# Hybrid decoder layer on eight cores: triangular masks of the attention tiles as GpSimd products instead of TensorE matmuls

## The chip, the cores and the metric

The kernel runs on all 8 cores of one Trainium2 chip. Each core computes two of the sixteen sequences, with no exchange between cores. The metric is the device time of the slowest core in microseconds (us), as the median of several runs. PE is TensorE, ACT ScalarE, DVE VectorE, POOL GpSimd, SP the engine that issues most DMAs.

## The reference

One decoder layer over x of shape (16, 2048, 1024). Two head groups read one combined projection of rmsnorm(x). Group A has 8 query heads in 2 key/value groups with three branches: compressed blocks, selected blocks and a sliding window. Group B is a retention with 4 heads. The mixed heads go through an output projection and a feed-forward network with squared relu. The change touches the masks of the selected and the window branch:

```python
    def sel_block(args):
        ...
        mask = (kpos <= tc[None, None, :, None, None])[:, :, None]
        p = masked_softmax(s.reshape(B, G, R, SEL_BLOCK, n_keys),
                           mask.reshape(B, G, 1, SEL_BLOCK, n_keys))
...
    diff = tq[:, :, None] - kpos[:, None, :]
    wmask = (diff >= 0) & (diff < WINDOW) & (kpos[:, None, :] >= 0)
    p_w = masked_softmax(s_w, wmask)
```

A key after the query is masked in both branches, and in the window branch (256 wide) a key 256 or more positions back too. With blocks of 128 keys by 128 queries, the first gives a triangle where key block and query block are the same, the second the opposite triangle two blocks behind.

## The kernel before, in words

A core works through 8 chunks of 512 positions (n = 0 to 7, four per sequence; ci = n mod 4). Weights come in items of 1 MB through five slots of SBUF (WS). For chunks 0 and 1 they are loaded and converted by DMAs that POOL issues (w_in, w_out, w_up, w_down, lines 1743 to 1760); SP writes each once to a cache in HBM, and reads it from there afterwards. In POOL's queue such a load waits for the last matmul on the slot's old weights and for the old weights' write to the cache.

**The order of work.** All five engines run one plan in the same order. `plan_order` merges seven streams of steps (attention, retention, feed-forward and output projection, norms, projections, compression, values) with a rough clock of each engine, the class `Clocks`: at every point it takes the open step with the lowest rank, which is its due time plus a penalty for the stall that it would cause. What a step costs in `Clocks` thus decides the order of the whole program. The feed-forward of chunk n-1 and the projections of chunk n+1 run between the steps of the attention of chunk n.

**The attention.** For each chunk, group g (2), branch (c compressed, w window, s selected) and head r (4), the keys are cut into pieces of up to 512 score columns (`pieces_of`): one for c, three for w, and 3, 7, 11 or 15 for s, by ci. In all there are 832 pieces in a core's program (64 c, 192 w, 576 s), and 384 of them hold a triangle: the three of w, and the last three of s. A piece goes through three steps. "score" on PE multiplies keys by queries into one of three PSUM banks (ring S, line 1028). Then, also on PE, a matmul of the identity with `tri` adds 0 or -30000 to each 128x128 triangle: line 1036 for the causal one, line 1040 for the window's far edge. ACT takes the exponential of the bank into one of five bf16 tiles PT (line 1340), which also frees the bank. "pv" on PE multiplies the tile, 128 columns at a time as stationary operand, by the values (line 1068, 65 moving columns: 64 values and a one for the sum). DVE then normalizes a head's branch (lines 1585 to 1614). `attention_steps` puts a piece's "pv" two scores behind its score (`flush(2)`); at the end of the w branch (`flush(0)`) what is pending is emptied, and a transpose of the selection mask (line 1087) follows.

**POOL** squares the relu of the feed-forward (line 1827, 256 times), does two of the steps of the retention gate (lines 1804 and 1812, 32 times each) and converts the retention state (line 1819, 32 times). The ACT engine writes the relu into one of two tiles and waits for POOL to have read the tile before.

## Time and profile before

| | before |
|---|---|
| median of 3 runs | 2076.28 us (2073.76 to 2077.57) |
| the profiled execution, its own time | 2074.63 us |
| its span on the slowest core (core 2) | 2072.9 us |
| spans of the eight cores | 2053.6 to 2072.9 us |
| PE busy with matmuls | 1821.6 us, 88% of the span |
| DVE, ACT, POOL busy | 54%, 50%, 21% |
| granted TensorE clock, mean of core 2 | 0.965 |

"Busy" of PE is the union of its matmuls' times. Matmuls are pipelined, so the time of a single one (219 ns for a 128-column one) is its latency; what one costs in a stream is the distance between the starts of two. The clock has two levels; 1.00 is 2.4 GHz, and a stretch at 0.5 ran at 1.2 GHz.

### The profile page before, as it was taken

What the parts mean: (1) busy time and instruction counts of PE and PEld (TensorE: products, weight loads), DVE (VectorE), ACT (ScalarE), POOL (GpSimd) and SP (SyncE); (2) the same over time, 40 slices, a digit from 0 to 9 for tenths busy, and PEclk for the clock granted to TensorE, in tenths of its full rate; (3) what the DMA queues carried; (4) which work ended last, traced back from release to release, by engine and by line L of the source; (5) the groups of instructions that cost most, each with busy time, mean ns of one, the idle gap of its engine ahead of it and who ended that gap; (6) DMA issues with size and microseconds to landing.
All of it is one profiled execution on the core that took longest, in us unless ns stands there. A gap on an engine that the chain in (4) does not pass through costs nothing.

```text
span 2072.9 us, 44743 instructions; the slowest of 8 cores (2053.6 to 2072.9 us)
## 1 busy us (share of the span) xinstructions
PE 1821.6 (88%) x13530; PEld 984.1 (47%) x13776; DVE 1118.7 (54%) x2649; ACT 1035.6 (50%) x2113; POOL 441.9 (21%) x421
## 2 busy tenths in 40 slices
PE   3657778988899999999979898999989998999799
PEld 2334335544554555545445455444555455555344
DVE  5458646675747356563466557474566626342322
ACT  3346535636653656646444356445565465555211
POOL 2130142222021321113112230123112230221122
PEclk9779999999999999999999999999999999999999
DMA  9996598958331444324443353424543235233442
GB/s 155 134 206 121 129 204 196 224 122 254 117 149 62 164 166 163 123 82 149 151 152 143 109 180 136 171 81 164 175 153 124 102 127 179 83 103 103 163 144 100
DMA packets 90466, 298.56 MB, mean 144 GB/s; under 512 B 10464, under 2 KB 50432, under 8 KB 65536
## 3 DMA queue, kind: packets, MB, share of 16 engines
q1 hardware_dynamic: 45648, 259.77, 36.0%
q0 software_dynamic: 44592, 35.93, 13.2%
q8 instruction: 124, 2.03, 0.4%
q14 instruction: 102, 0.84, 0.1%
HBM read 288.03 MB, written 43.57 MB: 160 GB/s over the span
## 4 chain that ended last, share of the span: by engine, by line
PE 68%; DVE 13%; issue 9%; ACT 4%; DMA 4%; POOL 1%; DVEq 1%; ACTq 0%; SPq 0%; POOLq 0%; another core or an unknown queue 0%
PE pb L1164 19%; PE pb L1180 19%; PE pb L1028 6%; PE pb L903 5%; PE pb L1147 5%; PE pb L958 4%; PE pb L1068 4%; DMA sb_xr<-x 3%; PE pb L885 1%; ACT sb_PT L1340 1%; DVE sb_rw L1454 1%; DVE sb_rw L1462 1%; ACT sb_rows L1214 1%; PE pb L1036 1%; DVE sb_rows L1429 1%
## 5 line engine op out<-in xcount | busy, mean ns | idle before, releaser
L1340 ACT ACTIVATE sb_PT<-pb 128x512 bf16<-128x512 f32 (+2 forms) x832 | 438.3, 577 | 234.0 <-PE pb L1068 154.6
L1180 PE MATMUL pb<-sb_WS,sb_actT 128*128 128x512 bf16 x1982 | 466.9, 381 | 23.5 <-DVE sb_rw L1454 6.5
L1164 PE MATMUL pb<-sb_T8h,sb_WS 128*128 128x512 bf16 x1990 | 465.9, 381 | 16.7 <-DVE sb_T8h L1440 6.7
L1827 POOL TENSOR_TENSOR sb_actT<-sb_relu_t 128x512 bf16<-128x512 f32 x256 | 274.9, 1077 | 669.9 <-ACT sb_relu_t L1374 669.1
L1721 DVE TENSOR_TENSOR sb_xh<-sb_xh,pb 128x512 f32<-128x512 f32 x256 | 174.6, 684 | 348.0 <-PE pb L1180 347.3
L1164 PEld LDWEIGHTS pb<-sb_T8h,sb_WS 128*128 128x128 bf16 x2048 | 195.4, 98 | 235.2 <-issue 22.4
L1180 PEld LDWEIGHTS pb<-sb_WS,sb_actT 128*128 128x128 bf16 x2048 | 193.8, 98 | 237.0 <-issue 31.0
L1374 ACT ACTIVATE sb_relu_t<-pb 128x512 f32<-128x512 f32 x256 | 152.2, 598 | 287.5 <-PE pb L1164 269.6
L903 PE MATMUL pb<-sb_T8x,sb_WS 128*128 128x512 bf16 x686 | 173.3, 396 | 30.7 <-DMA sb_WS<-w_in 19.1
L1028 PE MATMUL pb<-sb_QT,sb_ksT 128*128 128x512 bf16 (+3 forms) x595 | 189.3, 350 | 8.4 <-ACT sb_QT L1349 4.2
L1068 PE MATMUL pb<-sb_vs_aug,sb_PT 128*128 128x65 bf16 x2176 | 160.5, 194 | 22.0 <-ACT sb_PT L1340 17.5
L1068 PEld LDWEIGHTS pb<-sb_vs_aug,sb_PT 128*128 128x128 bf16 x2176 | 128.0, 98 | 101.5 <-issue 36.0
L1819 POOL CAST sb_state_bf<-sb_state 128x256 bf16<-128x256 f32 x32 | 12.9, 402 | 552.4 <-DVE sb_state L1666 533.2
L1147 PE MATMUL pb<-sb_WS,sb_mT 128*128 128x512 bf16 x494 | 116.5, 387 | 11.6 <-ACT sb_mT L1229 4.6
L958 PE MATMUL pb<-sb_WS,sb_T8x 128*128 128x512 bf16 x499 | 119.5, 383 | 6.8 <-ACT sb_xw L1315 1.9
L903 PEld LDWEIGHTS pb<-sb_T8x,sb_WS 128*128 128x128 bf16 x704 | 68.0, 101 | 111.7 <-issue 45.0
L885 PE MATMUL pb<-sb_ident,sb_rows 128*128 128x128 bf16 x512 | 45.7, 242 | 62.9 <-DVE sb_rows L1429 55.2
L1036 PE MATMUL pb<-sb_tri,sb_ident 128*128 128x128 bf16 x512 | 96.7, 223 | 2.6 <-ACT sb_QT L1349 2.4
L1589 DVE RECIPROCAL sb_rdi<-pb 128x4 f32<-128x4 f32 x128 | 22.5, 176 | 126.9 <-PE pb L1068 125.6
L1454 DVE TENSOR_TENSOR sb_rw<-pb,sb_sin 128x512 f32<-128x512 f32 x88 | 60.1, 683 | 55.5 <-PE pb L932 34.7
L1147 PEld LDWEIGHTS pb<-sb_WS,sb_mT 128*128 128x128 bf16 x512 | 49.4, 99 | 67.9 <-issue 16.3
L1240 ACT ACTIVATE sb_sqb<-pb 128x512 bf16<-128x512 f32 x56 | 33.4, 597 | 93.6 <-PE pb L903 92.6
(181 smaller groups left out, 2527.6 us busy)
## 6 DMA issues: line engine op xcount, KB each, us to landing
sb_WS<-wcache SPq DMA_DIRECT2D x168, 1024.0 KB, 5.4
sb_xr<-x SPq DMA_DIRECT2D x56, 512.0 KB, 4.8
wcache<-sb_WS SPq DMA_DIRECT2D x25, 1024.0 KB, 10.3
out<-sb_xh SPq DMA_DIRECT2D x32, 512.0 KB, 3.7
sb_WS<-w_in POOLq DMA_DIRECT2D x10, 1024.0 KB, 16.9
sb_WS<-w_up POOLq DMA_DIRECT2D x8, 1024.0 KB, 14.2
sb_WS<-w_down POOLq DMA_DIRECT2D x8, 1024.0 KB, 15.4
sb_WS<-wcache SPq DMA_DIRECT2D x6, 560.0 KB, 3.9
```

The lines of the kernel that those rows point to most:

```text
L903: mm = pe.matmul(bank[b], w[:, kc, TCOL[name]:TCOL[name] + 128], T8["x"][:, kc, :], start=kc == 0, stop=kc == 7, skip_group_check=True)
L958: mm = pe.matmul(bank[b], T8["x"][:, kc, t * 128:(t + 1) * 128], w[:, kc, :], start=kc == 0, stop=kc == 7, skip_group_check=True)
L1028: mm = pe.matmul(bank[b][:, col:col + hi - lo], kmat[:, g, at_ * 128:(at_ + 1) * 128], q[:, lo:hi], start=i == 0, stop=stage == "c", skip_ ...
L1036: mm = pe.matmul(bank[b][:, c0:c0 + 128], ident, tri[:, 0, :], start=False, stop=True, skip_group_check=True)
L1068: mm = pe.matmul(o3[:, qs, :], pt[:, c0:c0 + 128], v, start=opening, stop=last, skip_group_check=True)
L1147: mm = pe.matmul(bank[b], mT[t % 2][:, kc, :], w[:, kc, :], start=kc == 0, stop=kc == 7, skip_group_check=True)
L1164: mm = pe.matmul(bank[b], w[:, kc, fs * 128:(fs + 1) * 128], T8["h"][:, kc, :], start=kc == 0, stop=kc == 7, skip_group_check=True)
L1180: mm = pe.matmul(bank[b], actT[:, i, t * 128:(t + 1) * 128], w[:, i, :], start=i == 0, stop=i == 7, skip_group_check=True)
L1340: act.activation(PT[slot][:, lo:hi], bank[b][:, lo:hi], AF.Exp, scale=0.125).then_inc(*up("act_exp"))
L1374: act.activation(relu_t[fs % 2], bank[b], AF.Relu).then_inc(*up("act_up"))
L1721: dve.tensor_tensor(dst, dst, bank[b], ALU.add).then_inc(*up("dve_res"))
L1827: pool.tensor_tensor(actT[:, i, :], relu_t[fs % 2], relu_t[fs % 2], ALU.mult).then_inc(*up("pool_up"))
```

## The change

The matmuls of lines 1036 and 1040 go. `tri` now holds ones and zeros, the two triangles in the other order, and POOL multiplies the exponentials in PT by them in place, after ACT and before "pv". Neighbouring triangles of a tile are taken in one instruction (`edges_of`): 288 products of 128 columns and 224 of 256 columns, on 384 tiles. "pv" of such a piece now waits for POOL (semaphore pool_mask) instead of ACT; the PSUM bank is still freed by ACT. "pv" stands three scores behind its score instead of two, and there are six tiles PT instead of five. The rings of PSUM banks stay as they were. The planner's costs change with it: no time for masks on PE, 0.1 + 0.27 us per triangle on POOL.

```diff
-    c["c_trile"] = np.where(k <= q, 0.0, NEG).astype(np.float32)
-    c["c_trigt"] = np.where(k > q, 0.0, NEG).astype(np.float32)
+    c["c_trile"] = np.where(k <= q, 1.0, 0.0).astype(np.float32)
+    c["c_trigt"] = np.where(k > q, 1.0, 0.0).astype(np.float32)
...
-NPT = 5
+NPT = 6
...
+def edges_of(stage, ci, k):
+
+    if stage == "c":
+        return []
+    kind_at = {}
+    for kt, lo, hi, col in pieces_of(stage, ci)[k]:
+        dg = kt - 4 * ci
+        if dg >= 0:
+            kind_at[col + dg * 128 - lo] = 1
+        if stage == "w" and dg + 2 <= 3:
+            kind_at[col + (dg + 2) * 128 - lo] = 0
+    runs = []
+    for c0 in sorted(kind_at):
+        if runs and len(runs[-1][1]) == 1 and runs[-1][0] + 128 == c0 and (runs[-1][1][0], kind_at[c0]) != (1, 0):
+            runs[-1] = runs[-1][0], runs[-1][1] + (kind_at[c0],)
+        else:
+            runs.append((c0, (kind_at[c0],)))
+    return runs
...
-                    flush(2)
+                    flush(3)
...
-            done = self.run("pe", width / 2400 + 0.055 * masks, self.get(*b), *ready)
+            done = self.run("pe", width / 2400, self.get(*b), *ready)
...
+            for c0, kinds in edges_of(stage, n % NCH_FULL, k):
+                done = self.run("pool", 0.1 + 0.27 * len(kinds), done)
             self.put(done, "exp", *st[1:])
...
-                    if stage != "c":
-                        for kt, lo, hi, col in ps:
-                            dg = kt - 4 * ci
-                            if dg >= 0:
-                                c0 = col + dg * 128 - lo
-                                mm = pe.matmul(bank[b][:, c0:c0 + 128], ident, tri[:, 0, :], start=False, stop=True,
-                                               skip_group_check=True)
-                            if stage == "w" and dg + 2 <= 3:
-                                c0 = col + (dg + 2) * 128 - lo
-                                mm = pe.matmul(bank[b][:, c0:c0 + 128], ident, tri[:, 1, :], start=False, stop=True,
-                                               skip_group_check=True)
...
+                elif kind == "score" and edges_of(st[4], st[1] % NCH, st[5]):
+                    _, n, g, r, stage, k = st
+                    pt = PT[tok["PT", st[1:]]]
+                    if "masks" not in tok:
+                        pool.wait_ge(*tok["const", 0])
+                        tok["masks"] = True
+                    pool.wait_ge(*tok["exp", st[1:]])
+                    for c0, kinds in edges_of(stage, n % NCH, k):
+                        cut = pt[:, c0:c0 + 128 * len(kinds)].rearrange("p (a q) -> p a q", q=128)
+                        if kinds == (1, 1):
+                            keep = tri[:, 1:2, :].broadcast_to([128, 2, 128])
+                        else:
+                            keep = tri[:, kinds[0]:kinds[0] + len(kinds), :]
+                        a = pool.tensor_tensor(cut, cut, keep, ALU.mult)
+                    a.then_inc(*up("pool_mask"))
+                    tok["exp", st[1:]] = at("pool_mask")
```

The diff moves line numbers by up to 23 (line 1028 becomes 1046, 1068 becomes 1075, 1827 becomes 1850), and with the planner's costs the order of the whole program. Three places show it.

PE's queue in chunk 0, group 0, the window branch of the last two heads (kwT: window keys; vw_aug: window values; tri with ident: the masks). Before:

```order
L1028 MATMUL pb<-sb_QT,sb_kwT 128x256
L1036 MATMUL pb<-sb_tri,sb_ident 128x128
L1068 MATMUL pb<-sb_vw_aug,sb_PT 128x65 x4
L1028 MATMUL pb<-sb_QT,sb_kwT 128x384
L1028 MATMUL pb<-sb_QT,sb_kwT 128x128
L1036 MATMUL pb<-sb_tri,sb_ident 128x128
L1040 MATMUL pb<-sb_tri,sb_ident 128x128
L1036 MATMUL pb<-sb_tri,sb_ident 128x128
L1068 MATMUL pb<-sb_vw_aug,sb_PT 128x65 x3
L1028 MATMUL pb<-sb_QT,sb_kwT 128x384
L1036 MATMUL pb<-sb_tri,sb_ident 128x128
L1040 MATMUL pb<-sb_tri,sb_ident 128x128
```

The same place after the change, to the end of the branch:

```order
L1046 MATMUL pb<-sb_QT,sb_kwT 128x256
L1075 MATMUL pb<-sb_vw_aug,sb_PT 128x65 x2
L1046 MATMUL pb<-sb_QT,sb_kwT 128x384
L1046 MATMUL pb<-sb_QT,sb_kwT 128x128
L1075 MATMUL pb<-sb_vw_aug,sb_PT 128x65 x4
L1046 MATMUL pb<-sb_QT,sb_kwT 128x384
L1107 MATMUL pb<-sb_ident,sb_rkT 128x128 x2
L1075 MATMUL pb<-sb_vw_aug,sb_PT 128x65 x3
L1046 MATMUL pb<-sb_QT,sb_kwT 128x256
L1075 MATMUL pb<-sb_vw_aug,sb_PT 128x65 x2
L1114 MATMUL pb<-sb_rqx,sb_rkT 128x128 x4
L1075 MATMUL pb<-sb_vw_aug,sb_PT 128x65 x9
```

The masks between scores and value products are gone, each value product belongs to the piece three scores back, and at the end (last row) the products of the last three pieces, nine matmuls, follow one another.

POOL's queue in chunk 1, where the first window tiles are masked (actT: squared relu; WS from w_up, w_down: weight loads). Before:

```order
L1757 DMA sb_WS<-w_up 128x8x512
L1804 TENSOR_SCALAR sb_ge<-sb_ge 128x512
L1812 TENSOR_TENSOR sb_rgw<-sb_xw,sb_ge 128x512
L1760 DMA sb_WS<-w_down 128x8x512
L1827 TENSOR_TENSOR sb_actT<-sb_relu_t 128x512 x4
L1760 DMA sb_WS<-w_down 128x8x512
```

After:

```order
L1764 DMA sb_WS<-w_up 128x8x512
L1827 TENSOR_SCALAR sb_ge<-sb_ge 128x512
L1835 TENSOR_TENSOR sb_rgw<-sb_xw,sb_ge 128x512
L1767 DMA sb_WS<-w_down 128x8x512
L1821 TENSOR_TENSOR sb_PT<-sb_PT,sb_tri 128x256
L1821 TENSOR_TENSOR sb_PT<-sb_PT,sb_tri 128x128
L1821 TENSOR_TENSOR sb_PT<-sb_PT,sb_tri 128x256
L1850 TENSOR_TENSOR sb_actT<-sb_relu_t 128x512 x4
L1767 DMA sb_WS<-w_down 128x8x512
```

Three products stand directly behind a weight load, and ahead of four squares.

POOL's queue in the middle of the program, around the last gate steps of chunk 3, after the change:

```order
L1821 TENSOR_TENSOR sb_PT<-sb_PT,sb_tri 128x128
L1821 TENSOR_TENSOR sb_PT<-sb_PT,sb_tri 128x256
L1821 TENSOR_TENSOR sb_PT<-sb_PT,sb_tri 128x128
L1827 TENSOR_SCALAR sb_ge<-sb_ge 128x512
L1835 TENSOR_TENSOR sb_rgw<-sb_xw,sb_ge 128x512
L1827 TENSOR_SCALAR sb_ge<-sb_ge 128x512
L1835 TENSOR_TENSOR sb_rgw<-sb_xw,sb_ge 128x512
L1850 TENSOR_TENSOR sb_actT<-sb_relu_t 128x512
L1821 TENSOR_TENSOR sb_PT<-sb_PT,sb_tri 128x128
L1850 TENSOR_TENSOR sb_actT<-sb_relu_t 128x512
```

Between two products on tiles stand up to five long operations of the gate and the feed-forward. All of them stood in POOL's queue before; the products are new among them.

## Rows read from the trace of the kernel before

**Rows 1.** The page: busy time of each engine, and the chain by engine and line.

```profile
PE 1821.6 (88%) x13530; PEld 984.1 (47%) x13776; DVE 1118.7 (54%) x2649; ACT 1035.6 (50%) x2113; POOL 441.9 (21%) x421
...
PE 68%; DVE 13%; issue 9%; ACT 4%; DMA 4%; POOL 1%; DVEq 1%; ACTq 0%; SPq 0%; POOLq 0%; another core or an unknown queue 0%
PE pb L1164 19%; PE pb L1180 19%; PE pb L1028 6%; PE pb L903 5%; PE pb L1147 5%; PE pb L958 4%; PE pb L1068 4%; DMA sb_xr<-x 3%; PE pb L885 1%; ACT sb_PT L1340 1%; DVE sb_rw L1454 1%; DVE sb_rw L1462 1%; ACT sb_rows L1214 1%; PE pb L1036 1%; DVE sb_rows L1429 1%
```

**Rows 2.** A stretch of 100 us: busy time and count by engine, granted clock, DMA.

```profile
100.00:200.00 100.00, 65.11 (x605) 41.21 (x611) 70.76 (x214) 54.16 (x125) 20.95 (x21) 0.80 0.76 157
```

**Rows 3.** PE's waits: waiter, line waited for, us in total, times, longest.

```profile
PE pb L1068 <- ACT sb_PT L1340: 22.3, 33, 3.9
...
PE pb L1028 <- ACT sb_PT L1340: 6.8, 6, 3.5
```

**Rows 4.** Groups by line and shape: the mask matmuls.

```profile
L1036 PE MATMUL pb<-sb_tri,sb_ident 128*128 128x128 bf16 x512 | 96.7, 223 | 2.6 <-ACT sb_QT L1349 2.4
L1040 PE MATMUL pb<-sb_tri,sb_ident 128*128 128x128 bf16 x224 | 44.6, 222 | 0.0
```

**Rows 5.** PE in order of time at 1258 us, clock 1.00: value products, a score, three masks.

```profile
1258.04 0.29 PE L1068 MATMUL pb<-sb_vw_aug,sb_PT 128*128 128x65 bf16 x4
1258.16 0.38 PE L1028 MATMUL pb<-sb_QT,sb_kwT 128*128 128x384 bf16 x2
1258.38 0.22 PE L1036 MATMUL pb<-sb_tri,sb_ident 128*128 128x128 bf16 x1
...
1258.55 0.81 PE L903 MATMUL pb<-sb_T8x,sb_WS 128*128 128x512 bf16 x3
```

**Rows 6.** In order of time at 319 us, half clock: three masks; then a handoff from ACT to POOL and back.

```profile
319.31 0.31 PE L1040 MATMUL pb<-sb_tri,sb_ident 128*128 128x128 bf16 x1
...
319.63 3.89 PE L1164 MATMUL pb<-sb_T8h,sb_WS 128*128 128x512 bf16 x16
...
321.94 0.60 ACT L1374 ACTIVATE sb_relu_t<-pb 128x512 f32<-128x512 f32 x1 [1.36 <-PE pb L1164]
322.76 1.03 POOL L1827 TENSOR_TENSOR sb_actT<-sb_relu_t 128x512 bf16<-128x512 f32 x1 [12.27 <-ACT sb_relu_t L1374]
...
323.95 0.60 ACT L1374 ACTIVATE sb_relu_t<-pb 128x512 f32<-128x512 f32 x1 [1.41 <-POOL sb_actT L1827]
```

**Rows 7.** Groups by line and shape: POOL's operations.

```profile
L1827 POOL TENSOR_TENSOR sb_actT<-sb_relu_t 128x512 bf16<-128x512 f32 x256 | 274.9, 1077 | 669.9 <-ACT sb_relu_t L1374 669.1
L1804 POOL TENSOR_SCALAR sb_ge<-sb_ge 128x512 f32<-128x512 f32 x32 | 62.2, 1943 | 48.2 <-ACT sb_ge L1311 46.5
L1812 POOL TENSOR_TENSOR sb_rgw<-sb_xw,sb_ge 128x512 bf16<-128x512 f32 x32 | 41.7, 1303 | 151.0 <-ACT sb_ge L1322 126.2 <-DVE sb_ysb L1684 14.4 <-DVE sb_mrow L1691 9.3
L1819 POOL CAST sb_state_bf<-sb_state 128x256 bf16<-128x256 f32 x32 | 12.9, 402 | 552.4 <-DVE sb_state L1666 533.2 <-DVE sb_state L1663 12.9 <-PE pb L945 6.3
```

**Rows 8.** POOL in order of time: its smallest instruction, at the start of the program.

```profile
0.53 0.10 POOL L669 MEMSET const-float32-1.0<- 128x1 f32 x1
```

**Rows 9.** The relu squares by themselves: shortest, median and longest in ns.

```profile
L1827 POOL TENSOR_TENSOR sb_actT<-sb_relu_t x256: 1029/1041/1592, 268.3 to 2055.7; 128x512 bf16<-128x512 f32 x128
```

**Rows 10.** In order of time at 403 us: DVE and POOL, both reading SBUF.

```profile
403.06 0.69 DVE L1691 TENSOR_TENSOR sb_mrow<-sb_ysb,sb_rgw 128x512 bf16<-128x512 f32 x1 [0.24 <-DVE sb_ysb L1684]
...
403.07 1.58 POOL L1827 TENSOR_TENSOR sb_actT<-sb_relu_t 128x512 bf16<-128x512 f32 x1 [1.75 <-ACT sb_relu_t L1374]
...
403.67 1.53 DVE L1452 TENSOR_TENSOR sb_ru<-sb_qnb,sb_cos 128x512 f32<-128x512 bf16 x1
```

**Rows 11.** Groups by line and shape: first and last of nine DVE products of two SBUF tensors.

```profile
L1452 DVE TENSOR_TENSOR sb_ru<-sb_qnb,sb_cos 128x512 f32<-128x512 bf16 x88 | 63.4, 721 | 27.5 <-ACT sb_qnb L1244 25.6
...
L1489 DVE TENSOR_TENSOR sb_kcw<-sb_rw,sb_rs 64x256 bf16<-64x256 f32 x32 | 19.1, 597 | 1.7 <-DVE sb_rw L1462 1.2 <-ACT sb_rs L1258 0.2
```

**Rows 12.** In order of time at 300 us: POOL behind a cache write, PE at the same time.

```profile
309.53 0.95 POOL L1760 DMA_DIRECT2D sb_WS<-w_down  x1 [11.09 <-DMA wcache<-sb_WS]
...
314.82 1.01 PE L885 MATMUL pb<-sb_ident,sb_rows 128*128 128x128 bf16 x8 [12.68 <-DVE sb_rows L1429]
```

More of the change, by code:

```diff
@@ L442, in step @@
             width = sum(hi - lo for _, lo, hi, _ in ps)
-            masks = 0
-            if stage != "c":
-                b0 = 4 * (n % NCH_FULL)
-                masks = sum((kt >= b0) + (stage == "w" and kt - b0 + 2 <= 3) for kt, _, _, _ in ps)
             b = self.bank("S")
@@ L772, in build @@
         rsd = [sb(f"rsd{i}", [128, 4], F32) for i in range(2)]
-        PT = [sb(f"PT{i}", [128, CH], BF16) for i in range(5)]
+        PT = [sb(f"PT{i}", [128, CH], BF16) for i in range(NPT)]
         hx = [sb(f"hx{i}", [128, 2, 64], F32) for i in range(2)]
@@ L801, in build @@
                  "dve_ln", "dve_rope", "dve_proj", "dve_cmp", "dve_branch", "dve_topk", "dve_ret", "dve_res",
-                 "pool_up", "pool_ret", "pool_proj"]
+                 "pool_mask", "pool_up", "pool_ret", "pool_proj"]
         sems = {nm: es.enter_context(nc.semaphore(nm)) for nm in names}
@@ L1029, in pe_program @@
                                        q[:, lo:hi],
[L1030 to L1041 removed]
+                                       start=i == 0, stop=True, skip_group_check=True)
                     mm.then_inc(*up("pe_score"))
@@ L1331, in act_program @@
                     b, ready = tok["score", st[1:]]
-                    slot = slots % 5
+                    slot = slots % NPT
                     slots += 1
@@ L1774, in pool_program @@
                     pool.wait_ge(*tok["x0", 3])
-                    for dst, key in ((tri[:, 0, :], "c_trile"), (tri[:, 1, :], "c_trigt"), (ovl, "c_ovl"),
+                    for dst, key in ((tri[:, 0, :], "c_trigt"), (tri[:, 1, :], "c_trile"), (ovl, "c_ovl"),
                                      (cvalid, "c_cvalid"), (chot[64:96, :, :], "c_chot")):
```

2 lines of the change are left out of this document (removed).

## The prediction

> **What bounds the kernel now.** I read the page first: PE is busy 1821.6 us, 88% of the span, and holds 68% of the chain that ended last; no other engine has over 13% of the chain, and POOL is busy 441.9 us, 21% [rows 1]. So PE's stream is what the time is made of. Next the stretches of 100 us: from 100 to 200 us PE is busy only 65 us [rows 2], where chunk 0 has no feed-forward beside it; there a mask less on PE counts only in part. Then PE's waits [rows 3]: value products (line 1068) waited 22.3 us in 33 stays for an exponential, of 832 pieces, and scores waited 6.8 us in 6 for a bank. That is the wait which the change puts POOL into, and today it is nearly always covered by other work on PE.
>
> The sum below is made against the profiled execution, 2074.63 us of its own time on a span of 2072.9. The median of the runs is 2076.28, so I add 1.65 at the end.
>
> **What goes: 736 matmuls.** 512 stand on line 1036 and 224 on line 1040, each with its weight load [rows 4]. Their mean of 222 ns is latency. What one costs is the distance of starts: at clock 1.00 three of them move the next matmul from 1258.38 to 1258.55, 0.057 us each [rows 5]; at half clock three take 319.31 to 319.63, 0.107 each [rows 6]. 736 x 0.056 = 41 us. This is the upper bound of the gain on PE. For the lower bound I take the chain: line 1036 has 1% of it, some 20 us [rows 1], while its 512 matmuls have 512 x 0.056 = 28.7 us of stream, so about 70% of the masks lie on the chain. 0.7 x 41 = 28 us. Between 28 and 41 I take **-35**: where a mask is off the chain, PE gets ahead, and part of that is kept by the next chunk's work.
>
> **What comes: 512 products on POOL.** 736 triangles of 128 columns are 94,208 columns. No such product on bf16 tiles is in the trace. From below, the cast of one tensor takes 402 ns for 256 columns, 1.57 ns each; the square, which reads one tensor twice, 1041 ns for 512, 2.03 each; the gate product of two different tensors 1303 ns for 512, 2.54 each [rows 7, 9]. That makes 148 to 239 us. An instruction's fixed part is at most the 0.10 us of a one-column memset [rows 8], up to 51 us for 512. I take the gate product, since it too reads two tensors: 0.33 us for 128 columns, 0.65 for 256, 239 us in all. POOL then is busy some 680 us, 33%, and is no bound as an engine. What matters is the delay: a handoff from ACT to POOL took 322.54 to 322.76, 0.22 us, one from POOL to ACT 323.79 to 323.95, 0.16 us [rows 6]. The change swaps one handoff for two, so a masked tile is ready 0.5 us later with one product of 128 columns, 0.9 with one of 256, and 1.2 with both.
>
> Who waits for it: 384 value products' first matmuls on PE, and all that stands behind them there. Today 33 of 832 pieces, 4%, are not covered. The same 4% of 384 is 15 pieces, at a mean 0.85: **+13**. The ends of the window branch are the likeliest of these, since there the last three pieces' products follow one another, as the place in chunk 0 shows.
>
> **One more score ahead, six tiles.** A value product now has one more score (1258.16 to 1258.38, 0.22 us for 512 columns) and one more group of four products (0.12) in front of it [rows 5], 0.34 us more cover; in the 33 stays that is 11 us: **-11**. From the other side it may be worth nothing, since ring S still has three banks: a fourth score waits for the exponential of the first whatever stands behind it. The sixth tile costs nothing; it is what lets three pending pieces and their masks coexist.
>
> **POOL against DVE.** At 403.06 DVE and POOL started together, both on SBUF tensors. POOL's square took 1.58 us where the median is 1.04, and the DVE product that was issued next took 1.53 where its mean is 0.72, ending when POOL's did [rows 9 to 11]. So products of two SBUF tensors on DVE and POOL's instructions shut each other out here. Nine groups of DVE do this, 480 instructions and 315 us, 15% of the span [rows 11]; the products are busy 239 us, 12%. Then 480 x 0.12 = 58 of DVE's start under a mask and wait half of it, 0.23 us: 13 us, and DVE holds 13% of the chain: 2 us. 512 x 0.15 = 77 masks start under one of DVE's and wait 0.35 us: 27 us, of which 4% shows on PE: 1 us. **+3**. The Trainium skill (SBUF — State Buffer, "two separate sides") says that the two engines hold a shared port pair as an exclusive lock for a whole instruction, the loser being blocked; the trace agrees with the rows at 403 us.
>
> **The sum:** -35 + 13 - 11 + 3 = -30 us: 2074.6 - 30 = 2044.6, and with the 1.65 to the median **2046 us**, 1.5% faster.
>
> **Queues that are passed.** In POOL's queue of chunks 0 and 1 the products stand behind weight loads. One of those waited 11.09 us for a cache write, until 309.53 [rows 12], and the change puts three window products directly behind a load of that kind. In the same stretch PE stood 12.68 us for rows of x until 314.82, so there the load's wait would be hidden. I cost it at nothing; without that cover it is up to 11 us, once or twice. In the other direction, weight loads and relu squares now stand behind products that wait for ACT. ACT runs the same plan and is 50% busy, so this costs the products' own 0.3 to 0.65 us, and the relu has two tiles in turn. The exponentials start earlier by the masks that stood between score and ACT, 0.06 to 0.17 us; that is in the range, not in the sum.
>
> **Rivals.**
> 1. *The masks were paid, but half of it doesn't come back* (2063 us, chance 0.20). PE keeps only the chain's 28 us, and the three banks make the deeper look-ahead worth nothing: -28 + 13 + 3 = -12. For it: scores already wait 6.8 us for banks [rows 3]. Against it: 96% of the pieces are covered today [rows 3].
> 2. *POOL's queue is late: slower* (2099 us, 0.12). The products stand behind gate operations of 1.94 and 1.30 us and squares of 1.08 [rows 7], as at the place in chunk 3, five in a row. If a quarter of the 384 tiles, 96, came 0.6 us late to PE beyond what is covered, that is 58 us against 35: 2074.6 - 35 + 58 = 2098, 2099 at the median. It decides from 35 / 384 = 0.09 us per masked tile. For it: DVE holds POOL up through the state's conversion, which stood 533 us behind DVE in all [rows 7], and the planner knows POOL only roughly. Against it: POOL will be idle two thirds of the time, and PE's other work lies between score and product nearly everywhere.
> 3. *DVE and POOL shut each other out on the path* (2080 us, 0.06). By the rule of the trace at 403 us, with every collision paid on PE: 13 + 27 = 40 instead of 3, so -35 + 13 - 11 + 40 = +7 against 2074.6, 2083 at the median, and 2077 with PE's gain at 41. I put it at 2080. The Trainium skill (GPSIMD Engine Reference, "Engine selection") speaks against the move as such: two-input elementwise work belongs to VectorE, being about twice as slow on GpSimd. By that the products would be cheaper on DVE; here DVE is busy 54% and POOL 21% [rows 1], so the row of the loads weighs more than the speed of one product.
> 4. *The new order as a whole is better* (2023 us, 0.12). All 41 us come back, the look-ahead takes the 22.3 us, and POOL's delay is covered: -41 - 22 + 10 = -53.
>
> **The numbers.** The forecast has 0.50. About 0.2% (4 us) is what a measurement of this kernel can tell from no change. Faster by more than that: forecast, rivals 1 and 4, 0.82, less 0.04 of rival 1's upper tail: 0.78. Within 0.2%: that 0.04 and half of rival 3: 0.07. Slower: rival 2 and the rest of 3: 0.15. The range 2020 to 2078 takes in the forecast with both bounds of PE's gain (2040 to 2053), rivals 1 and 4 with their spread, and leaves out rival 2 and small tails.
>
> **What would show it.** In the profile after: no lines 1036 and 1040; PE's busy time down by 35 to 60 us (union of overlapping matmuls); a new POOL group of 512 products with means near 330 and 650 ns, and POOL at 640 to 740 us; POOL among those that PE's value products wait for, with about 10 to 15 us, and PT's 22.3 us from ACT less. The forecast is wrong if PE's waits for the new line exceed 35 us (rival 2), if the products' means are far over 0.65 us or the nine DVE groups grow by over 5% (rival 3), or if scores' waits for ACT rise by 10 us (rival 1). A new order also moves the waits for rows of x, 3% of the chain [rows 1], by amounts that I cannot derive; if they carry the difference, my steps were not tested.

## The result and the profile after

The changed kernel is slower: it stands at 1.0038 times the kernel before, with a 95% interval of 1.0026 to 1.005. That is 0.38%, some 8 us. (Some executions of either kernel were disturbed, with a lower clock on one die; they are in no number here.) Single runs took 2077.5 to 2087.7 us, against 2069.1 to 2077.6 before. The profiled execution of after was one of the quickest, 2077.75 us on a span of 2076.7. Below, 1% of a ratio is 20.8 us.

The page of after, busy times and the chain by engine, answers to [rows 1]:

```profile
PE 1829.4 (88%) x13040; PEld 948.8 (46%) x13040; DVE 1163.4 (56%) x2649; ACT 1031.4 (50%) x2113; POOL 737.0 (35%) x933
...
PE 64%; DVE 16%; issue 10%; ACT 4%; DMA 3%; POOL 2%; DVEq 1%; ACTq 0%; SPq 0%; POOLq 0%
```

PE issues 736 matmuls less, and the two pages seem to show it busy no less: 1829.4 us against 1821.6 in [rows 1]. But the trace of that core before lacks 246 of its 13776 matmul records. On the six cores of each kernel whose records are complete, PE was busy 1836 to 1844 us before and 1822 to 1829 after, 13 us less on average. DVE has the same work as before and is busy longer, with 16% of the chain instead of 13%.

POOL's groups in after, by form (out<-in, count | busy us, mean ns | idle before, releaser), answer to [rows 7]:

```profile
L1850 POOL TENSOR_TENSOR sb_actT<-sb_relu_t 128x512 bf16<-128x512 f32 x256 | 275.4, 1077 | 431.4 <-ACT sb_relu_t L1381 429.9
L1821 POOL TENSOR_TENSOR sb_PT<-sb_PT,sb_tri 128x256 bf16<-128x256 bf16 x224 | 165.9, 743 | 161.7 <-ACT sb_PT L1347 160.5
L1821 POOL TENSOR_TENSOR sb_PT<-sb_PT,sb_tri 128x128 bf16<-128x128 bf16 x288 | 142.5, 500 | 358.8 <-ACT sb_PT L1347 358.7
```

The products take 142.5 + 165.9 = 308 us, where 239 were estimated. Ahead of 116 of the 512 products POOL stood idle for an exponential, 519 us in all, so its queue as a whole was not short of time; ahead of the others it was not idle that long, and this view doesn't say how late they were.

PE's waits in after (waiter, line waited for, us in total, times, longest) answer to [rows 3]:

```profile
PE pb L903 <- DVE sb_rows L1436: 51.5, 23, 12.9
PE pb L921 <- DMA sb_WS<-w_in: 17.6, 3, 9.3
PE pb L1075 <- POOL sb_PT L1821: 16.6, 43, 0.8
PE pb L1046 <- ACT sb_PT L1347: 15.9, 23, 3.0
PE pb L1075 <- DVE sb_sctmp L1604: 11.0, 7, 3.1
PE pb L976 <- DVE sb_rw L1461: 9.0, 3, 3.8
PE pb L1075 <- DVE sb_otmp L1611: 8.2, 7, 2.7
```

The value products' 22.3 us on ACT are gone, and 16.6 us on POOL stand in their place, 43 stays of at most 0.8 us. Scores wait 15.9 us for the exponentials that free their banks, where it was 6.8. Summed over all rows of this view, PE waits less for ACT than before (55.5 against 82.1 us) and more for DVE (139.5 against 122.0), an engine that the change gives nothing to do.

DVE's groups in after with tensors in SBUF on both sides answer to [rows 11]:

```profile
L1459 DVE TENSOR_TENSOR sb_ru<-sb_qnb,sb_cos 128x512 f32<-128x512 bf16 x88 | 71.2, 810 | 25.8 <-ACT sb_qnb L1251 24.0
L1598 DVE TENSOR_TENSOR sb_ff<-sb_rdi,sb_gates 128x4 f32<-128x4 f32 x192 | 49.8, 259 | 20.6 <-DVE sb_rdi L1596 0.7
L1691 DVE TENSOR_SCALAR sb_ysb<-sb_ysb,sb_mv,sb_rsd 128x128 f32<-128x128 f32 x128 | 45.0, 414 | 11.0 <-ACT sb_rsd L1373 11.0
L1476 DVE TENSOR_TENSOR sb_rqx<-sb_rw,sb_xit 64x512 bf16<-64x512 f32 x32 | 29.1, 909 | 2.8 <-DVE sb_rw L1469 2.4
L1496 DVE TENSOR_TENSOR sb_kcw<-sb_rw,sb_rs 64x256 bf16<-64x256 f32 x32 | 21.4, 669 | 1.7 <-DVE sb_rw L1469 1.4
```

Each of these five means has grown: the product of line 1459 was 721 ns and is 810, that of line 1496 (1489 before) was 597 and is 669. The nine groups of [rows 11] together went from 315 to 335 us. Not every form grew (line 1617, a product of 128x256, went from 483 to 467 ns), and not all of it is the products' doing: the new order without any masks, below, already has line 1459 at 754 ns and the nine at 318 us.

How one collision looks is shown by POOL and then DVE of after, in order of time at 623 us (start, us, instruction):

```profile
622.49 1.24 POOL L1850 TENSOR_TENSOR sb_actT<-sb_relu_t 128x512 bf16<-128x512 f32 x1 [0.93 <-ACT sb_relu_t L1381]
623.69 1.49 POOL L1821 TENSOR_TENSOR sb_PT<-sb_PT,sb_tri 128x256 bf16<-128x256 bf16 x2
```

```profile
622.14 0.69 DVE L1698 TENSOR_TENSOR sb_mrow<-sb_ysb,sb_rgw 128x512 bf16<-128x512 f32 x1 [0.24 <-DVE sb_ysb L1691]
622.75 1.53 DVE L1459 TENSOR_TENSOR sb_ru<-sb_qnb,sb_cos 128x512 f32<-128x512 bf16 x1
```

POOL's relu square overlaps DVE's product of line 1698 and ends at 623.73; DVE's next product, begun at 622.75, takes 1.53 us instead of 0.72 and ends at 624.28, and POOL's two mask products end at 625.18. PE in the same place:

```profile
624.95 0.28 PE L1075 MATMUL pb<-sb_vs_aug,sb_PT 128*128 128x65 bf16 x4 [0.41 <-POOL sb_PT L1821]
```

A value product stood 0.41 us for line 1821. This is the pattern of [rows 10], now with a third party behind it. In both places DVE's long product ends some 0.55 us after POOL's square, not with it (405.20 against 404.65, and 624.28 against 623.73), as if it had stood until the square was done and then run for most of its usual 0.68 us.

### The profile page after: what moved, and what is told of

The parts are those of the page before. It is cut to its first block, busy times and chain, and to the rows that moved or that the text cites. A ratio compares the mean times of both kernels' runs of the same rounds, so it can differ in the third digit from the quotient of the medians.

```text
span 2076.7 us, 44413 instructions; the slowest of 8 cores (2063.6 to 2076.7 us)
## 1 busy us (share of the span) xinstructions
PE 1829.4 (88%) x13040; PEld 948.8 (46%) x13040; DVE 1163.4 (56%) x2649; ACT 1031.4 (50%) x2113; POOL 737.0 (35%) x933
## 4 chain that ended last, share of the span: by engine, by line
PE 64%; DVE 16%; issue 10%; ACT 4%; DMA 3%; POOL 2%; DVEq 1%; ACTq 0%; SPq 0%; POOLq 0%
PE pb L1171 18%; PE pb L1187 18%; PE pb L1046 6%; PE pb L1154 5%; PE pb L976 5%; PE pb L921 5%; PE pb L1075 3%; DMA sb_xr<-x 2%; DVE sb_rw L1461 1%; PE pb L903 1%; DVE sb_rw L1469 1%; DVE sb_ru L1459 1%; DVE sb_ysb L1691 1%; ACT sb_PT L1347 1%; ACT sb_rows L1221 1%
## 5 line engine op out<-in xcount | busy, mean ns | idle before, releaser
L1347 ACT ACTIVATE sb_PT<-pb 128x512 bf16<-128x512 f32 (+2 forms) x832 | 433.7, 578 | 218.1 <-PE pb L1075 160.7
L1187 PE MATMUL pb<-sb_WS,sb_actT 128*128 128x512 bf16 x2048 | 476.7, 383 | 16.5 <-DVE sb_xh L1728 5.1
L1821 POOL TENSOR_TENSOR sb_PT<-sb_PT,sb_tri 128x128 bf16<-128x128 bf16 (+1 forms) x512 | 298.9, 606 | 520.5 <-ACT sb_PT L1347 519.2
L1171 PE MATMUL pb<-sb_T8h,sb_WS 128*128 128x512 bf16 x2048 | 474.0, 381 | 7.8 <-DVE sb_T8h L1447 7.2
L1046 PE MATMUL pb<-sb_QT,sb_ksT 128*128 128x512 bf16 (+3 forms) x640 | 201.4, 353 | 23.8 <-ACT sb_PT L1347 14.8
L921 PE MATMUL pb<-sb_T8x,sb_WS 128*128 128x512 bf16 x704 | 178.9, 400 | 26.7 <-DMA sb_WS<-w_in 17.6
L976 PE MATMUL pb<-sb_WS,sb_T8x 128*128 128x512 bf16 x512 | 126.3, 396 | 15.8 <-DVE sb_rw L1461 9.0
L1154 PE MATMUL pb<-sb_WS,sb_mT 128*128 128x512 bf16 x512 | 123.7, 398 | 10.0 <-DVE sb_xh L1715 3.7
L903 PE MATMUL pb<-sb_ident,sb_rows 128*128 128x128 bf16 x512 | 44.6, 238 | 61.1 <-DVE sb_rows L1436 51.5
L1459 DVE TENSOR_TENSOR sb_ru<-sb_qnb,sb_cos 128x512 f32<-128x512 bf16 x88 | 71.2, 810 | 25.8 <-ACT sb_qnb L1251 24.0
L976 PEld LDWEIGHTS pb<-sb_WS,sb_T8x 128*128 128x128 bf16 x512 | 49.8, 101 | 77.8 <-issue 28.8
```

The source lines that it names most:

```text
L921: mm = pe.matmul(bank[b], w[:, kc, TCOL[name]:TCOL[name] + 128], T8["x"][:, kc, :], start=kc == 0, stop=kc == 7, skip_group_check=True)
L976: mm = pe.matmul(bank[b], T8["x"][:, kc, t * 128:(t + 1) * 128], w[:, kc, :], start=kc == 0, stop=kc == 7, skip_group_check=True)
L1046: mm = pe.matmul(bank[b][:, col:col + hi - lo], kmat[:, g, at_ * 128:(at_ + 1) * 128], q[:, lo:hi], start=i == 0, stop=True, skip_group_ch ...
L1154: mm = pe.matmul(bank[b], mT[t % 2][:, kc, :], w[:, kc, :], start=kc == 0, stop=kc == 7, skip_group_check=True)
L1171: mm = pe.matmul(bank[b], w[:, kc, fs * 128:(fs + 1) * 128], T8["h"][:, kc, :], start=kc == 0, stop=kc == 7, skip_group_check=True)
L1187: mm = pe.matmul(bank[b], actT[:, i, t * 128:(t + 1) * 128], w[:, i, :], start=i == 0, stop=i == 7, skip_group_check=True)
```

## The experiments

The theory before the first run: the masks' 35 us came back in full, and either the value products' wait on POOL, or POOL and DVE shutting each other out, took them away. The rival: PE never had the 35 us to give, or the new order itself is worse. The twelve kernels are variants of the one before or after. "Old order" is two scores ahead, five tiles and the planner's old costs; "new order" is that of after.

### New order without masks

After without its branch on POOL, value products waiting for the exponential. The output lacks the triangular masks.

```diff
-                elif kind == "score" and edges_of(st[4], st[1] % NCH, st[5]):
...
-                        a = pool.tensor_tensor(cut, cut, keep, ALU.mult)
-                    a.then_inc(*up("pool_mask"))
-                    tok["exp", st[1:]] = at("pool_mask")
```

> Leaves out all triangular masks (the output is not the reference's); everything else, the order of the program too, is the changed kernel's. Theory P (the products on POOL give back what PE saves, by their delay on PE's value products and by POOL and DVE shutting each other out): without them the time falls by 40 us or more against the change, to 2030 to 2045. Theory O (the new order of the program is itself worse, by waits for DVE and for PSUM banks that have nothing to do with POOL): it stays within 12 us of the change, at 2070 to 2085. If both share it, 2050 to 2065.

Measured: 0.9811 (0.9775 to 0.9847). Everything that masks on POOL cost is therefore 1.0038 - 0.9811, 2.3% or 47 us. Theory P's range holds (2038.4 and 2039.1 us); the new order is not at fault.

### New order, masks as matmuls on PE

The constants are -30000 and 0 again, and the branch on POOL is gone.

```diff
-                                       start=i == 0, stop=True, skip_group_check=True)
+                                       start=i == 0, stop=stage == "c", skip_group_check=True)
+                    for c0, kinds in edges_of(stage, ci, k):
+                        for j, kind_ in enumerate(kinds):
+                            mm = pe.matmul(bank[b][:, c0 + 128 * j:c0 + 128 * j + 128], ident, tri[:, kind_, :],
+                                           start=False, stop=True, skip_group_check=True)
```

> The changed kernel's order, three scores ahead and six tiles, but the masks as 736 matmuls on PE again and no products on POOL. Theory P: about the time of before plus or minus 8 us, 2068 to 2084, since the order is as good as the old one. Theory O: slower than both kernels, 2105 to 2125, the order's loss on top of the masks' 41 us.

Measured: 0.9908 (0.9881 to 0.9934), so the order alone is worth 19 us, and the 736 matmuls cost 0.9908 - 0.9811, 20 us, not 35. It took 2057.2 to 2060.7 us, faster than either theory had it and faster than both kernels of the case.

### Old order, products on POOL

```diff
-                                mm = pe.matmul(bank[b][:, c0:c0 + 128], ident, tri[:, 0, :], start=False, stop=True,
...
+                    pool.wait_ge(*tok["exp", st[1:]])
...
+                        a = pool.tensor_tensor(cut, cut, keep, ALU.mult)
+                    a.then_inc(*up("pool_mask"))
+                    tok["exp", st[1:]] = at("pool_mask")
```

The branch on POOL is that of the change; two ahead, five tiles and the old costs stay.

> The products on POOL, but the order of the program, two scores ahead and five tiles of before. Theory P: as slow as the change or slower, 2080 to 2110, since each product's delay meets one score less of cover. Theory O: the gain that was forecast appears, 2040 to 2060.

Measured: 1.0298 (1.026 to 1.0337), 2138.9 and 2141.1 us, beyond even theory P's range. PE's waits in this kernel's profile, first rows:

```profile
PE pb L1077 <- POOL sb_PT L1823: 63.7, 59, 3.5
PE pb L905 <- DVE sb_rows L1438: 61.9, 19, 16.0
```

With a plan that doesn't know of POOL's part, the value products stand 63.7 us for it; the new order brings that to 16.6.

### Old order without masks

The matmuls of lines 1036 and 1040 taken out of before, nothing in their place.

```diff
-                                mm = pe.matmul(bank[b][:, c0:c0 + 128], ident, tri[:, 0, :], start=False, stop=True,
...
-                                mm = pe.matmul(bank[b][:, c0:c0 + 128], ident, tri[:, 1, :], start=False, stop=True,
```

> Before without any triangular mask (the output is not the reference's), in its own order: what 736 mask matmuls are worth on PE. From the rows between 28 and 41 us, so 2035 to 2048 against 2076, by both theories. If it is under 15 us, the masks lay in gaps of PE, and the forecast's first term was wrong.

Measured: 0.9929 (0.9902 to 0.9957). In the old order the masks are worth 15 us, under both theories' 28 and just at the mark for masks that lay in gaps of PE. So PE's part of the gain is 15 to 20 us in either order, by ratios that leave 6 and 9 us of play.

### Products on a tile that nobody waits for

After, with the same 512 products on a tile of their own; the value products wait for ACT alone. Since all products now write one tile, each waits for the one before; their means are those of after, 498 and 740 ns.

```diff
-                    pt = PT[tok["PT", st[1:]]]
+                    pt = spare
...
-                        a = pool.tensor_tensor(cut, cut, keep, ALU.mult)
-                    a.then_inc(*up("pool_mask"))
-                    tok["exp", st[1:]] = at("pool_mask")
+                        pool.wait_ge(*at("pool_mask"))
+                        pool.tensor_tensor(cut, cut, keep, ALU.mult).then_inc(*up("pool_mask"))
```

> The changed kernel's order; POOL makes the same 512 products at the same places of its queue, each after the exponential, but on a tile that nobody else reads; the value products wait for ACT alone (the masks are left out of the result). Against the same order with no products (0.981 of before, some 2036 us) and the change (1.004). Theory L (POOL and DVE shut each other out, and POOL's other work is late): most of the 47 us between these two is here, 2065 to 2085. Theory D (the delay of the value products): little of it is here, 2038 to 2050. Both equal: 2052 to 2062.

Measured: 0.9991 (0.9968 to 1.0014). Theory L's range holds, 2071.4 to 2076.2 us. This is the run that decides. Against the kernel without masks (0.9811) products that nobody waits for cost 1.8%, 37 us with 9 of play; the wait itself (to 1.0038) adds 10, with 5 of play. The pages of the kernel without masks and of this one:

```profile
span 2037.3 us, 43516 instructions; the slowest of 8 cores (2022.8 to 2037.3 us)
...
PE 1806.2 (89%) x13040; PEld 945.0 (46%) x13040; DVE 1122.1 (55%) x2649; ACT 1032.0 (51%) x2113; POOL 439.1 (22%) x421
```

```profile
span 2075.1 us, 44928 instructions; the slowest of 8 cores (2061.4 to 2075.1 us)
...
PE 1825.9 (88%) x13040; PEld 952.6 (46%) x13040; DVE 1165.4 (56%) x2650; ACT 1032.3 (50%) x2113; POOL 749.0 (36%) x934
```

DVE's same work takes 43 us longer (1122 to 1123 us on all eight cores against 1163 to 1166), ACT's not, and PE's same 13040 matmuls take 20 us longer (1803 to 1807 us against 1820 to 1826 over the cores with complete records, 16 us on average). DVE's groups without masks, and then with products on the spare tile (its lines stand 2 lower):

```profile
L1459 DVE TENSOR_TENSOR sb_ru<-sb_qnb,sb_cos 128x512 f32<-128x512 bf16 x88 | 66.4, 754 | 26.4 <-ACT sb_qnb L1251 24.6
L1598 DVE TENSOR_TENSOR sb_ff<-sb_rdi,sb_gates 128x4 f32<-128x4 f32 x192 | 45.2, 236 | 20.6 <-DVE sb_rdi L1596 0.7
L1691 DVE TENSOR_SCALAR sb_ysb<-sb_ysb,sb_mv,sb_rsd 128x128 f32<-128x128 f32 x128 | 36.2, 349 | 10.1 <-ACT sb_rsd L1373 10.1
L1476 DVE TENSOR_TENSOR sb_rqx<-sb_rw,sb_xit 64x512 bf16<-64x512 f32 x32 | 25.2, 786 | 2.8 <-DVE sb_rw L1469 2.4
```

```profile
L1461 DVE TENSOR_TENSOR sb_ru<-sb_qnb,sb_cos 128x512 f32<-128x512 bf16 x88 | 69.9, 794 | 27.2 <-ACT sb_qnb L1252 25.1 <-DVE sb_rkT L1469 0.5
L1600 DVE TENSOR_TENSOR sb_ff<-sb_rdi,sb_gates 128x4 f32<-128x4 f32 x192 | 53.1, 276 | 20.0
L1693 DVE TENSOR_SCALAR sb_ysb<-sb_ysb,sb_mv,sb_rsd 128x128 f32<-128x128 f32 x128 | 41.3, 387 | 11.2 <-ACT sb_rsd L1374 11.0
L1478 DVE TENSOR_TENSOR sb_rqx<-sb_rw,sb_xit 64x512 bf16<-64x512 f32 x32 | 29.8, 932 | 2.8 <-DVE sb_rw L1471 2.4
```

The delay is spread over many forms: 5 to 19% on these four, nothing on some others (line 1621 went from 466 to 461 ns). Two of the four, `ff` (192 tiny products) and `ysb` (one tensor and two scalars per row), I had not counted as colliding at all. Summed by kind, the nine groups of [rows 11] took 20 us of the 43, the `ff` products 8, the other 144 products of two SBUF tensors 7, and TENSOR_SCALAR with its tensor in SBUF 8. DVE's 1134 instructions with an operand in PSUM took 564 us in both kernels.

How DVE's 43 us come with 38 on the span shows in two ways. Summed over PE's list of waits, those on DVE grow from 136.7 to 154.4 us, 18 us; all others together stay at 87.4. And PE's granted clock falls. The stretches of 200 us (length, then PE busy and its matmuls, granted clock, DMA share, GB/s), first without masks, then with the spare products:

```profile
200.00:400.00 200.00, 171.08 (x1163) 0.94 0.85 186
400.00:600.00 200.00, 175.35 (x1370) 0.96 0.62 173
```

```profile
200.00:400.00 200.00, 167.04 (x1126) 0.93 0.83 179
400.00:600.00 200.00, 173.04 (x1285) 0.92 0.63 170
```

From 400 to 600 us PE is busy almost as long and starts 85 matmuls fewer, at a clock of 0.92 instead of 0.96: more of the stretch ran at 1.2 GHz instead of 2.4. The two stretches don't hold quite the same work. Over all eight cores the clock of this one was 0.95 to 0.97 without the products and 0.91 to 0.95 with them. Over the span the two cores shown have 0.965 and 0.953, all cores 0.964 to 0.968 and 0.953 to 0.960. The extra busy time is of the same size as the extra waits. That the added idle places caused the lower clock is how I read it; no run separated the two.

### Handoff alone

```diff
-                    pt = PT[tok["PT", st[1:]]]
+                    pt = spare
...
+                    pool.wait_ge(*at("pool_mask"))
+                    pool.memset(pt[:, 0:1], 0.0).then_inc(*up("pool_mask"))
                     tok["exp", st[1:]] = at("pool_mask")
```

> The changed kernel's order; POOL makes one memset of one column per masked piece after its exponential, and the value products wait for it as in the change (the masks are left out of the result). So the two handoffs and POOL's queue stay in the path, without the products' duration and without their reads of SBUF. Theory L: near the order with no products, 2036 to 2045. Theory D: a good part of the 47 us, 2050 to 2070, the more the smaller the part of a product's own duration.

Measured: 0.9831 (0.9798 to 0.9864), 4 us over the kernel without masks, which is inside the intervals. Theory L's range holds. Passing 384 tiles over an engine that does next to nothing with them is almost free.

### The look-ahead in the old plan, masks on PE

Against before:

```diff
-NPT = 5
+NPT = 6
...
-                    flush(2)
+                    flush(3)
```

> Before with three scores ahead and six tiles, the masks as matmuls on PE, and the planner's costs of before, so a third order of the program. If the look-ahead is what makes the new order better with masks on PE (0.991 of before), this is as good or better: 2045 to 2062. If that order was a lucky one, this one is within 6 us of before, 2068 to 2080.

Measured: 0.9965 (0.9946 to 0.9984), 7 us of the order's 19, so between the two expectations.

### New costs alone, masks on PE

Two ahead and five tiles; only what the planner believes is changed.

```diff
-            done = self.run("pe", width / 2400 + 0.055 * masks, self.get(*b), *ready)
+            done = self.run("pe", width / 2400, self.get(*b), *ready)
...
+            for c0, kinds in edges_of(stage, n % NCH_FULL, k):
+                done = self.run("pool", 0.1 + 0.27 * len(kinds), done)
```

> Masks on PE, two scores ahead and five tiles as before, but the planner's costs of the change. It completes a square with before (1.000), three ahead at the old costs (0.9965) and three ahead at the new costs (0.991). If look-ahead and costs add up, 0.994 of before, 2058 to 2066. If the new costs are only good by chance with three ahead, 2070 to 2090.

Measured: 0.9963 (0.9948 to 0.9977), 8 us, near the expected sum. With the 7 us of the look-ahead that makes 15 of 19; the parts add up within their intervals. The plan now puts a delay behind the exponential that isn't there. I take it that this spaces score and value product further apart, but didn't try it apart.

### Four ahead, masks on PE

Against the new order with masks on PE:

```diff
-                    flush(3)
+                    flush(4)
```

> Masks on PE, the planner's costs of the change, four scores ahead in six tiles, still three PSUM banks. If the banks cap what look-ahead can give, it is no better than three ahead: 2052 to 2068. If there is more to have, 2035 to 2050.

Measured: 2059.7 and 2061.2 us in two runs, too few for a ratio, as with three ahead, 2057.2 to 2060.7. A fourth score brings nothing; that the three banks of ring S are the reason was not tried apart.

### The products on DVE

```diff
-                done = self.run("pool", 0.1 + 0.27 * len(kinds), done)
+                done = self.run("dve", 0.06 + 0.09 * len(kinds), done)
...
+                        a = dve.tensor_tensor(cut, cut, keep, ALU.mult)
```

> The change with the products on DVE instead of POOL, 0.06 + 0.09 us per triangle in the planner's costs, so again an order of its own. DVE would not be shut out by POOL for them, and bf16 products of 128 columns should take it 0.15 to 0.2 us, 80 us in all. Theory L: better than the change, 2040 to 2065. Theory D: DVE's queue is longer than POOL's (56% busy), so the value products wait at least as long: 2075 to 2110.

Measured: 2099.3 and 2109.7 us in two runs, too few for a ratio. DVE's new groups, and PE's waits for them:

```profile
L1420 DVE TENSOR_TENSOR sb_PT<-sb_PT,sb_tri 128x128 bf16<-128x128 bf16 x288 | 74.9, 268 | 143.9 <-ACT sb_PT L1347 143.3
L1420 DVE TENSOR_TENSOR sb_PT<-sb_PT,sb_tri 128x256 bf16<-128x256 bf16 x224 | 71.2, 318 | 22.3 <-ACT sb_PT L1347 21.2
```

```profile
PE pb L903 <- DVE sb_rows L1452: 63.8, 27, 12.9
PE pb L1075 <- DVE sb_PT L1420: 30.2, 33, 3.3
```

A product is about half as long as on POOL, 268 and 318 ns against 500 and 743. The Trainium skill (GPSIMD Engine Reference, "Engine selection") puts two-input work on GpSimd at about twice the time; the trace agrees. Yet the kernel is slower still, as theory D had it. DVE stands idle some 165 us for exponentials with its own work queued behind, the value products stand 30.2 us for it, and PE's waits on DVE sum to 197 us, 58 more than in after.

### Memsets that nobody waits for

To part reading from mere presence on POOL: as the spare products, but each of the 736 triangles is a memset of 256 columns.

```diff
-                        pool.tensor_tensor(cut, cut, keep, ALU.mult).then_inc(*up("pool_mask"))
+                        for _ in range(len(kinds) - 1):
+                            pool.memset(spare[:, 0:256], 0.0).then_inc(*up("pool_mask"))
+                            pool.wait_ge(*at("pool_mask"))
+                        pool.memset(spare[:, 0:256], 0.0).then_inc(*up("pool_mask"))
```

> As the run with products on a spare tile (0.999 of before), but each product is replaced by a memset of 256 columns of that tile (two of them for a product of 256 columns): POOL is still occupied at the same places of its queue and writes SBUF, but reads nothing. The value products wait for ACT alone and the masks are left out of the result. If the loss comes from POOL reading SBUF while DVE reads two SBUF tensors, the time falls to the order without products, 2033 to 2045. If it comes from POOL's queue being fuller (squares, gate and state late), it stays as far as the memsets are as long, 2055 to 2075.

Measured: 0.9862 (0.9834 to 0.989), 2041.0 to 2047.6 us, at the upper end of the first range. The page, and two of DVE's groups:

```profile
PE 1811.5 (89%) x13040; PEld 946.5 (46%) x13040; DVE 1128.1 (55%) x2650; ACT 1030.9 (50%) x2113; POOL 665.8 (33%) x1158
```

```profile
L1600 DVE TENSOR_TENSOR sb_ff<-sb_rdi,sb_gates 128x4 f32<-128x4 f32 x192 | 45.2, 235 | 20.0
L1693 DVE TENSOR_SCALAR sb_ysb<-sb_ysb,sb_mv,sb_rsd 128x128 f32<-128x128 f32 x128 | 37.2, 371 | 10.2 <-ACT sb_rsd L1374 10.0 <-issue 0.2
```

162.4 + 70.8 = 233 us of memsets raise DVE's busy time by 6 us, to 1128.1, and the time by 11, with 9 of play. The 308 us of two-input products raise them by 43 and 37. So some 11 of the 37 may be POOL's fuller queue and not its reads. `ff` is back at its time without masks (236 ns), but `ysb` is not (371 ns against 349): memsets read nothing and still delay it, so the reads don't explain `ysb`.

### One-input selects in place of the products

The same triangles, as affine selects of POOL in place: one tensor in SBUF is read, the condition comes from indices, 672 instructions instead of 512, since the 160 pairs of opposite triangles take two. The value products wait as in after.

```diff
+                        if kinds == (0, 1):
+                            for kd in kinds:
...
-                        if kinds == (1, 1):
-                            keep = tri[:, 1:2, :].broadcast_to([128, 2, 128])
-                        else:
-                            keep = tri[:, kinds[0]:kinds[0] + len(kinds), :]
-                        a = pool.tensor_tensor(cut, cut, keep, ALU.mult)
+                        kd = kinds[0]
+                        a = pool.affine_select(cut, cut, [[0, len(kinds)], [2 * kd - 1, 128]], ALU.is_ge, zero_reg,
+                                               base=kd - 1, channel_multiplier=1 - 2 * kd)
```

> The changed kernel with affine selects in place of the products: POOL reads one tensor (the tile itself) instead of two, with no mask tensor; 672 instructions. If a read of SBUF by POOL is what shuts DVE out, the loss goes by POOL's time in them: were they half as long as the products, 2055 to 2068; as long or longer, 2075 to 2100. If only instructions of POOL with two inputs collided, near 2045.

Measured: 0.9896 (0.9867 to 0.9925), 2048.5 to 2055.7 us, 1.4% under after and between the expectations for a read of any kind and for two inputs alone. Page and POOL's groups of this kernel:

```profile
PE 1816.6 (89%) x13040; PEld 946.8 (46%) x13040; DVE 1131.1 (55%) x2649; ACT 1031.9 (50%) x2113; POOL 657.3 (32%) x1093
```

```profile
L1820 POOL TENSOR_SCALAR_AFFINE_SELECT sb_PT<-sb_PT 128x128 bf16<-128x128 bf16 x320 | 102.3, 341 | 164.5 <-ACT sb_PT L1347 164.1
L1825 POOL TENSOR_SCALAR_AFFINE_SELECT sb_PT<-sb_PT 128x128 bf16<-128x128 bf16 x288 | 99.9, 351 | 366.5 <-ACT sb_PT L1347 366.1
...
L1825 POOL TENSOR_SCALAR_AFFINE_SELECT sb_PT<-sb_PT 128x256 bf16<-128x256 bf16 x64 | 30.4, 474 | 8.4 <-ACT sb_PT L1347 8.0
```

POOL is busy 232.6 us with them and DVE 1131.1, 9 us more than without masks.

The busy sums mix instructions of different lengths, so I also set each DVE instruction that ran beside mask work of POOL alone against the median of its own form with POOL idle. The table says how much longer it was on average, in us; the ranges are over the eight cores, the counts are per core:

| DVE's instruction | beside spare products | beside selects | beside memsets |
|---|---|---|---|
| product of two SBUF tensors | 0.12 to 0.13 (some 215 of them) | 0.03 to 0.04 (168) | 0.00 (210) |
| TENSOR_SCALAR, tensor in SBUF | 0.10 to 0.11 (82) | 0.02 to 0.03 (75) | 0.05 to 0.06 (86) |
| any with an operand in PSUM | 0.00 (240) | 0.00 (174) | 0.00 (227) |

A select thus does delay a product of two tensors, by about a quarter of what a mask product does, and a memset doesn't. With this instruction POOL can carry the masks. The kernel stands level with the new order and its masks left on PE (0.9908); the intervals overlap, and I can't tell the two apart.

## Why the prediction was wrong

It said 2046 us and faster; the kernel is 0.4% slower. The sum was -35 + 13 - 11 + 3 = -30. Measured by the same four terms, from the ratios above, it is -20 + 10 - 19 + 37 = +8. The intervals of the ratios leave 9 us of play on the 20 and on the 37, 5 on the 10 and 6 on the 19; each term but the wait's is off by more than that.

**POOL against DVE: said +3, was +37. This is the step that failed**: 34 of the 38 us between the two sums. The other three terms were off by +15, -3 and -8. The 37 is all that the products' presence on POOL costs; the memsets' 11 us say that a part of it may come without any read. I had the mechanism, from one place at 403 us (where I misread DVE's product as ending with POOL's; it ended 0.55 us later), and mis-sized it three times over. First, I counted nine groups of DVE, which took 20 of the 43 us; I left out the small products, the others of two SBUF tensors, and the scalings, which took the rest. Second, I priced DVE's delay at 13 us (chance of an overlap times half a mask); it was 43, with products of 0.50 and 0.74 us instead of 0.33 and 0.65. Third, and worst, I multiplied it by DVE's 13% of the chain, although rival 3 had the right form: what DVE lost came with a loss of nearly the same size, 38 us of span for 43 of DVE. The share of the chain says where the last path ran once; it doesn't say how much of a delay spread over the whole span has slack to hide in. The page already had the better hint: PE's waits on DVE are its largest item, 122.0 us over the whole list of before.

**Rival 3** (0.06) is what came, and its 2080 us is the nearest of the values given. Two thirds of its price were POOL's delay paid on PE, though (27 of 40 us); the runs show DVE's, 37, and the whole wait for POOL at 10. One of its two conditions is met: the nine DVE groups grew by 6%, from 315 to 335 us, where the sign was over 5%. The other, a mean far over 0.65 us for the wide product, came as 0.74.

**Masks off PE: said -35, was -20 in the new order and -15 in the old.** The lower bound of 28 was too high, in the old order beyond the interval. The chain's 1% for line 1036 was read as if the path were the same without it. PE's busy time fell by some 13 us where 35 to 60 were foretold. The doubt of rival 1 was right here (its sum, by its own terms, is 2064 and not 2063).

**Look-ahead: said -11, was -19** for the new order as a whole; the extra score and tile alone are worth 7. The planner's costs, which the prediction didn't price, were worth another 8, and the two together agree with the 19 within the play of the ratios. The sign that I had named for rival 1 was scores' waits for ACT rising by 10 us. For the banks alone they rose by 9; with those for the queries of line 1356 (7.1 us, 4.2 before) by 12, and the order gained all the same.

**Value products waiting for POOL: said +13, was +10**, and in the profile 16.6 us in 43 stays against 15 stays estimated, of 0.39 us instead of 0.85. The total was right by luck, from a count and a mean that were both off. Rival 2 did not come: its sign was over 35 us on the new line. It does describe the old order with products, where they were 63.7.

**The products' price: said 239 us in all, was 308.** The shortest took 0.42 us where I took 0.33 for 128 columns; the cast, the square and the gate product, all of 256 columns or more, didn't show what a short product costs. From 0.50 us for 128 columns and 0.74 for 256, an instruction's fixed part is some 0.26 us by my estimate, not at most the memset's 0.10.

**POOL's busy time** came out at 737, within the 640 to 740 foretold. **The weight load behind a cache write**, costed at nothing, did not show: POOL's weight loads of line 1764 stood 2.2 us for the cache write in all, and PE waited for POOL's relu tiles 2.3 us, as in the kernel without masks. **Rows of x** moved PE's wait by 4 us only, 55.2 to 51.5.

The Trainium skill (SBUF — State Buffer, "two separate sides") lets a two-input DVE instruction and any GpSimd instruction that reads SBUF shut each other out for a whole instruction. The trace agrees for the two-input products and for the memsets, which read nothing and cost DVE's two-tensor products 0.00 us. The selects read SBUF and should count in full, but a DVE product of two tensors that began inside a select, with 0.15 us of it left on average, was only 0.04 us longer; inside a spare product the two numbers are 0.30 and 0.17. Here the measurement decides.

What stays open: which part of the 37 us is DVE's longer instructions, which the clock and which POOL's fuller queue; why a select disturbs DVE so much less (it reads one tensor instead of two, but it is another instruction too, and no run parts these); and what delays TENSOR_SCALAR beside a memset.

## What to carry to other kernels

Before moving elementwise work to POOL, list every DVE group whose tensors all lie in SBUF, scalings and tiny forms among them (those with an operand in PSUM were not delayed here), and where the limiting engine already waits for DVE, as PE does here, price DVE's delay as if it were paid in full. Put the moved instructions on a spare tile first: that run parts the cost of their presence from the cost of waiting for them. If POOL must take them, try other instructions for the same work, as the affine select here; and test the new schedule without the new work, since here half of the change's good lay in the order alone.

## What the runs showed of the hardware

- Beside products of two SBUF tensors on POOL, DVE's products of two SBUF tensors took 0.12 to 0.13 us longer on average, beside one-input selects 0.03 to 0.04, beside memsets nothing. DVE's instructions with an operand in PSUM were not longer. TENSOR_SCALAR on a tensor in SBUF was longer beside all three, by 0.10, 0.02 and 0.05 us.
- Over the kernel, 308 us of such products on POOL raised DVE's busy time from 1122 to 1165 us while both engines have idle time left; memsets (233 us) and selects (232.6 us) raised it to 1128 and 1131.
- On POOL, a select of 128 columns in place took 341 to 351 ns on average, a product of the same size 500; of 256 columns 474 and 743.
- The same 13040 matmuls kept PE busy 1806 us at a mean granted clock of 0.965, and 1826 at 0.953. As I read it, work that was delayed elsewhere came back on PE twice, as waits and as clock.
